# Hybrid pool and gated-DeltaNet block: 32x32 diagonal blocks inverted through powers of their 8x8 blocks and one joint of four, with the masking on GpSimd

## The diff under test

The inversion of the 32x32 blocks is rewritten. GpSimd masks the diagonal blocks of `NA`: their 8x8 blocks go to `Xq` (`blocks_of_8`), and what is left between the 8x8 blocks stays in place in `NA` (`blocks_between`). VectorE transposes the first. Six TensorE products (S1 to S6) replace the nine of levels 0 to 4: S1 to S3 make the 8x8 inverses as a product of (1 + N), (1 + N^2) and (1 + N^4), S4 to S6 the 32x32 ones in the same way from the blocks between. S2 and S5 multiply by a pair of matrices, 64 columns for 32. The masked copies of VectorE become additions and transposes (`blocks_step`). The copies of the four 32x32 inverses onto the diagonal of `Um` move from ScalarE to GpSimd (`diagonal`); those to `Th` stay on ScalarE (`half_diagonal`), and the first join no longer stands behind `Um`'s. ScalarE copies four products per chunk for seven, and no identity blocks. At the start GpSimd builds two masks in place of five. Two GpSimd orders change: `w_lo_sub(NM - 1)` goes ahead of `decay_weights(0)`, and behind the recurrence the roots of the output norm go ahead of the two `g_hi`/`g_lo` splits, which both wait for `s_y6`. The first feed-forward weight load also waits for the state product of chunk 5.

```diff
-            for lv in range(Q_LEVELS):
-                b = 1 << lv
-                m = lmask_p[:, lv, :].rearrange("p (a h r) -> p a h r", h=2, r=b)
-                o = one.rearrange("p (a h r) -> p a h r", h=2, r=b)
-                ch.link(g.affine_select(out=m, in_=o, compare_op=ALU.is_ge, fill=0.0, base=-b,
-                                        pattern=[[-2 * b, P // (2 * b)], [-2 * P, 2], [0, b]],
-                                        channel_multiplier=1))
-                ch.link(g.affine_select(out=m, in_=m, compare_op=ALU.is_ge, fill=0.0,
-                                        base=2 * b - 1,
-                                        pattern=[[2 * b, P // (2 * b)], [0, 2], [0, b]],
-                                        channel_multiplier=-1))
+            for i, r in enumerate((B8, Q)):
+                m, n = mask_p[:, i, :], P // r
+                mb = m.rearrange("p (a r) -> p a r", r=r)
+                ch.link(g.affine_select(out=mb, in_=one.rearrange("p (a r) -> p a r", r=r),
+                                        compare_op=ALU.is_ge, fill=0.0, base=0,
+                                        pattern=[[-r, n], [0, r]], channel_multiplier=1))
+                ch.link(g.affine_select(out=mb, in_=mb, compare_op=ALU.is_ge, fill=0.0, base=r - 1,
+                                        pattern=[[r, n], [0, r]], channel_multiplier=-1))
+                ch.link(g.affine_select(out=m, in_=m, compare_op=ALU.is_gt, fill=0.0, base=0,
+                                        pattern=[[1, P]], channel_multiplier=-1))
+            ch.link(g.tensor_tensor(mask_p[:, 1, :], mask_p[:, 1, :], mask_p[:, 0, :], ALU.subtract))
             for q in range(NQ):
                 r = quarter(q)
-                ch.link(g.tensor_copy(lmask[r, :, :], lmask_p[r, :, r]))
+                ch.link(g.tensor_copy(m8[r, :], mask_p[r, 0, r]))
+                ch.link(g.tensor_copy(moff[r, :], mask_p[r, 1, r]))
                 ch.link(g.tensor_copy(ident_q[r, :], ident[r, r]))
             g.memset(wpb[:, :, :], 0.0).then_inc(s_const, 1)
...
+            def masked_blocks(cc, dst, m, step):
+                for q in range(NQ):
+                    r = quarter(q)
+                    src = NA[POS[cc]][r, :, r]
+                    g.tensor_tensor(src if dst is None else dst[r, :, :], src,
+                                    m[r, :].unsqueeze(1).to_broadcast([Q, HEADS, Q]),
+                                    ALU.mult).then_inc(s_msk, 1)
+                pool.wait_ge(*masked(cc, step))
+
+            def blocks_of_8(cc):
+                pool.wait_ge(s_na, 2 * cc + 2)
+                masked_blocks(cc, Xq[POS[cc]], m8, 0)
+
+            def blocks_between(cc):
+                masked_blocks(cc, None, moff, 1)
+
+            def diagonal(cc):
+                pool.wait_ge(*ready(cc, S6 + 1))
+                pool.wait_ge(s_zero, min(cc + 1, RING))
+                for q in range(NQ):
+                    g.tensor_copy(Um[cc % RING][quarter(q), :, quarter(q)],
+                                  Uq[POS[cc]][quarter(q), :, :]).then_inc(s_um, 1)
+                pool.wait_ge(s_um, NQ * (cc + 1))
...
+            w_lo_sub(NM - 1)
             pool.wait_ge(s_ada_used, 4 * KT)
             decay_weights(0)
-            w_lo_sub(NM - 1)
             pool.wait_ge(s_rk, NCH // 2)
             pool.wait_ge(s_scr, 1)
             pool.wait_ge(s_pool_in, 1)
@@ -757,38 +795,63 @@
             decay(0)
             w_lo_sub(NM)
             rk_tri(1)
+            blocks_of_8(0)
+            decay(1)
             decay_weights(2)
-            decay(1)
             w_lo_sub(NM + 1)
+            rk_tri(2)
+            blocks_of_8(1)
+            decay(2)
+            pool.wait_ge(s_e, 2 * NB)
+            blocks_of_8(2)
+            for cc in BATCHES[0]:
+                blocks_between(cc)
             pool.wait_ge(s_proj, NM)
             for n in range(NB):
                 g.memset(Um[n][:, :, :], 0.0).then_inc(s_zero, 1)
-            rk_tri(2)
-            decay(2)
             decay_weights(3)
             w_lo_sub(NM + 2)
             rk_tri(3)
             w_lo_sub(NM + 3)
             decay(3)
             decay_weights(4)
+            pool.wait_ge(s_slg, 5)
+            for cc in BATCHES[0]:
+                diagonal(cc)
...
+            pool.wait_ge(s_e, 2 * 6)
+            for cc in BATCHES[1]:
+                blocks_of_8(cc)
             for n in range(NB, RING):
                 g.memset(Um[n][:, :, :], 0.0).then_inc(s_zero, 1)
-            g.memset(Sm[:, :, :], 0.0).then_inc(s_s, 2)
+            pool.wait_ge(s_zero, RING)
+            for cc in BATCHES[1]:
+                blocks_between(cc)
...
             d_lo_sub(0)
+            for gr in range(2):
+                r = slice(G3 * gr, G3 * gr + G3)
+                pool.wait_ge(s_oms, gr + 1)
+                g.tensor_tensor(oc[:, 1, r], oc[:, 0, r], mhalf[:, r], ALU.pow).then_inc(s_ort, 1)
+            pool.wait_ge(s_y6, 2)
             for h in range(G_POOL):
                 pool.wait_ge(s_gld[h], 16)
                 ch.link(g.tensor_copy(g_hi[h][:, :, :], g_raw[h][:, :, :]))
                 g.tensor_tensor(g_lo[h][:, :, :], g_raw[h][:, :, :], g_hi[h][:, :, :].bitcast(F32),
                                 ALU.subtract).then_inc(s_g0, 1)
-                if h == 0:
-                    for gr in range(2):
-                        r = slice(G3 * gr, G3 * gr + G3)
-                        pool.wait_ge(s_oms, gr + 1)
-                        g.tensor_tensor(oc[:, 1, r], oc[:, 0, r], mhalf[:, r],
-                                        ALU.pow).then_inc(s_ort, 1)
-                    pool.wait_ge(s_y6, 2)
             pool.wait_ge(s_h2ms, 1)
...
-            def level_x(cc, lv):
+            def step_copy(cc, step):
                 p, b = POS[cc], ps[:, bank(cc), :]
-                act.wait_ge(s_xmm, x_level(cc, lv))
-                if lv <= Q_LEVELS:
-                    dst, src = Xq[p][:, :, :], by_q(b)
+                act.wait_ge(*product(cc, (S1, S4, X5, X6)[step]))
+                if step == X6_COPY:
+                    dst, src = Xh[p][P // 2:, :, :], by_q(b, 2 * Q)[P // 2:]
                 else:
-                    dst, src = Xh[p][P // 2:, :, :], by_q(b, 2 * Q)[P // 2:]
+                    dst, src = Bq[p][:, 0] if step == P2_COPY else Xq[p][:, :, :], by_q(b)
                 a.activation(dst, src, ACT.Copy).then_inc(s_xc, 1)
 
-            def diagonal(cc):
-
-                p = POS[cc]
-                act.wait_ge(s_u, q_level(cc, Q_LEVELS - 1))
-                act.wait_ge(s_t, q_level(cc, Q_LEVELS - 1))
-                act.wait_ge(s_zero, min(cc + 1, RING))
+            def half_diagonal(cc):
+
+                act.wait_ge(*ready(cc, S6 + 1))
                 for q in range(2):
-                    a.activation(Th[p][quarter(q), :, quarter(q)], Tq[p][quarter(q), :, :],
-                                 ACT.Copy)
-                for q in range(NQ):
-                    last = a.activation(Um[cc % RING][quarter(q), :, quarter(q)],
-                                        Uq[p][quarter(q), :, :], ACT.Copy)
-                last.then_inc(s_um, 1)
+                    last = a.activation(Th[POS[cc]][quarter(q), :, quarter(q)],
+                                        Tq[POS[cc]][quarter(q), :, :], ACT.Copy)
+                last.then_inc(s_th, 1)
...
-            def new_blocks(cc, lv, src):
-                T, U = Tq[POS[cc]], Uq[POS[cc]]
-                masked(T, lv, src).then_inc(s_t, 1)
-                dve.wait_ge(s_t, q_level(cc, lv))
-                v.transpose(flat(U), flat(T)).then_inc(s_u, 1)
-
-            def level_t(cc, lv):
-                U, p, b = Um[cc % RING], POS[cc], ps[:, bank(cc), :]
-                if lv == 0:
-                    dve.wait_ge(s_xmm, x_level(cc, 0))
-                    dve.wait_ge(s_tid, cc + 1)
-                    if cc >= NB:
-                        dve.wait_ge(s_um, before_in(cc) + 1)
-                    new_blocks(cc, 0, by_q(b))
-                    return
-                dve.wait_ge(s_y, level(cc, lv))
-                if lv < Q_LEVELS:
-                    new_blocks(cc, lv, by_q(b[:, YC:]))
-                elif lv == Q_LEVELS:
-
-                    dve.wait_ge(s_zero, min(cc + 1, RING))
-                    v.tensor_copy(Th[p][quarter(1), :, quarter(0)], by_q(b[:, YC:])[quarter(1)])
-                    for q in (0, 2):
-                        last = v.tensor_copy(U[quarter(q), :, quarter(q + 1)],
-                                             by_q(b[:, YC:])[quarter(q)])
-                    last.then_inc(s_uh, 1)
+            def blocks_start(cc):
+
+                p = POS[cc]
+                T = Tq[p]
+                dve.wait_ge(*masked(cc, 0))
+                if cc >= NB:
+                    dve.wait_ge(s_um, NQ * (before_in(cc) + 1))
+                    dve.wait_ge(s_th, before_in(cc) + 1)
+                v.transpose(flat(T), flat(Xq[p])).then_inc(s_t[POS[cc]], 1)
```

(219 more changed lines are left out.)

169 lines of the change are left out of this document (74 added, 95 removed).

## The computation

```python
def chunk_gated_delta_rule(q, k, v, g, beta):       # 6 heads of 128
    ...
    decay = jnp.where(causal, jnp.exp(jnp.where(causal, gdiff, 0.0)), 0.0)
    kb = k * beta[..., None]
    lower = jnp.where(strict, jnp.einsum('bhnid,bhnjd->bhnij', kb, k) * decay, 0.0)
    eye = jnp.eye(CHUNK, dtype=jnp.float32)
    rhs = jnp.concatenate([v * beta[..., None], kb * jnp.exp(g)[..., None]], axis=-1)
    sol = lax.linalg.triangular_solve(eye + lower, rhs, left_side=True, lower=True,
                                      unit_diagonal=True)
    ...
    def step(state, inp):
        q_c, k_c, u_c, w_c, g_c, qk_c = inp
        v_new = u_c - jnp.einsum('bhik,bhkv->bhiv', w_c, state)
        o_c = (jnp.einsum('bhik,bhkv->bhiv', q_c * jnp.exp(g_c)[..., None], state)
               + jnp.einsum('bhij,bhjv->bhiv', qk_c, v_new))
        g_last = g_c[..., -1:]
        state = (state * jnp.exp(g_last)[..., None]
                 + jnp.einsum('bhik,bhiv->bhkv', k_c * jnp.exp(g_last - g_c)[..., None], v_new))
        return state, o_c

def reference(...):
    hn = modulate(rms_norm(h, norm_mix_gain[l]), sh_m, sc_m)      # sh, sc, gt: silu(c) @ w_ada
    u, qkv, z, b, a = jnp.split(hn @ w_in[l], splits, axis=-1)
    mix = jnp.concatenate([y_pool, y_gdn], axis=-1) @ w_out[l]
    h = h + gt_m * mix
    hn = modulate(rms_norm(h, norm_ffn_gain[l]), sh_f, sc_f)
    gate, up = jnp.split(hn @ w_gate_up[l], 2, axis=-1)
    h = h + gt_f * ((jax.nn.silu(gate) * up) @ w_down[l])
    return rms_norm(h, norm_final_gain)
```

## Baseline

| what | value |
|---|---|
| median of 3 runs | 609.19 us (608.45 to 617.26) |
| the profiled execution | 602.57 us |
| span of its slowest core (core 1) | 601.0 us |
| spans of the cores | 591.4 to 601.0 us |
| busy share: PE, DVE, ACT, POOL | 85%, 59%, 37%, 41% |
| chain that ended last, by engine | PE 53%, issue 12%, POOL 10%, DMA 10%, DVE 9%, ACT 5% |

### One profiled run, no edit

The page is one execution under the profiler, slowest core; times in us unless marked ns, Lnnn a source line. Parts: engine busy times, 40 slices in busy tenths (PEclk is TensorE's granted clock), DMA queues, the critical chain, the costliest instruction groups (busy, mean ns, idle before and its releaser), DMA issues.

```text
span 601.0 us, 15474 instructions; the slowest of 8 cores (591.4 to 601.0 us)
## 1 busy us (share of the span) xinstructions
PE 512.0 (85%) x6321; PEld 424.4 (71%) x6321; DVE 357.5 (59%) x583; ACT 221.1 (37%) x319; POOL 248.6 (41%) x144
## 2 busy tenths in 40 slices
PE   0989999999899996987697977888889679999983
PEld 0568678887677775886596876788777247787762
DVE  2588449568848787147356445556455359965643
ACT  4355241441420430531228012251144038566661
POOL 8864541330730667692522501300005700745572
PEclk9999979999799997867876679878999899999998
DMA  8989235245627762011000000000159847799930
GB/s 229 341 281 275 91 102 139 80 137 175 212 104 215 231 219 70 2 48 39 5 4 2 2 4 4 5 2 3 50 170 311 280 176 280 257 324 343 351 126 35
DMA packets 18377, 86.00 MB, mean 143 GB/s; under 512 B 2116, under 2 KB 2820, under 8 KB 13060
## 3 DMA queue, kind: packets, MB, share of 16 engines
q1 hardware_dynamic: 17312, 83.43, 42.0%
q10 hardware_dynamic: 772, 1.51, 0.8%
q0 software_dynamic: 224, 0.08, 0.1%
HBM read 84.49 MB, written 0.52 MB: 141 GB/s over the span
## 4 chain that ended last, share of the span: by engine, by line
PE 53%; issue 12%; POOL 10%; DMA 10%; DVE 9%; ACT 5%; SPq 0%; DVEq 0%; POOLq 0%; ACTq 0%
PE ps L1933 10%; PE ps L1857 10%; PE ps L1752 10%; DMA w_raw<-w_in 7%; PE ps L1798 4%; PE ps L2175 3%; PE ps L1718 2%; POOL d_lo L795 2%; POOL w_lo L699 2%; DMA g_raw<-w_gu 2%; PE ps L2135 2%; PE ps L1909 2%; DVE g_lo L1605 2%; PE ps L2202 2%; PE ps L2180 1%
## 5 line engine op out<-in xcount | busy, mean ns | idle before, releaser
L699 POOL TENSOR_TENSOR w_lo<-w_raw,w_hi 128x1024 fp32r<-128x1024 f32 x26 | 68.1, 2628 | 113.7 <-ACT w_hi L849 113.7
L795 POOL TENSOR_TENSOR d_lo<-d_raw,d_hi 128x2048 fp32r<-128x2048 f32 x11 | 56.0, 5100 | 112.9 <-ACT d_hi L969 112.9
L1605 DVE TENSOR_TENSOR g_lo<-g_raw,g_hi 128x2048 fp32r<-128x2048 f32 x20 | 55.5, 2804 | 21.1 <-ACT g_hi L964 21.1
L849 ACT ACTIVATE w_hi<-w_raw 128x1024 fp32r<-128x1024 f32 x26 | 27.4, 1057 | 97.4 <-DMA w_raw<-w_in 97.2
L1752 PE MATMUL ps<-hn_hi,w_lo 128*128 128x512 f32 x160 | 54.9, 425 | 1.9 <-POOL w_lo L699 1.9
L1752 PE MATMUL ps<-hn_lo,w_hi 128*128 128x512 f32 x160 | 51.7, 405 | 0.0
L1752 PE MATMUL ps<-hn_hi,w_hi 128*128 128x512 f32 x160 | 50.8, 399 | 0.0
L1257 DVE SCALAR_TENSOR_TENSOR ada_acc<-ada_w,cols,ada_acc 128x1024 f32<-128x1024 f32 x28 | 44.8, 1599 | 6.5 <-DMA ada_w<-w_ada 3.8
L1188 DVE SCALAR_TENSOR_TENSOR acc<-ps,cols,acc 128x1023 f32<-128x1023 f32 (+2 forms) x36 | 46.1, 1281 | 3.8
L964 ACT ACTIVATE g_hi<-g_raw 128x2048 fp32r<-128x2048 f32 x20 | 37.9, 1915 | 20.2 <-DMA g_raw<-w_gu 20.2
L732 POOL TENSOR_TENSOR Em<-Em,rkt 128x384 f32<-128x384 f32 x16 | 15.6, 998 | 71.0 <-ACT Em L898 71.0
(11 more groups left out here) (269 smaller groups left out, 1179.9 us busy)
## 6 DMA issues: line engine op xcount, KB each, us to landing
g_raw<-w_gu SPq DMA_DIRECT2D x22, 1024.0 KB, 11.3
ada_w<-w_ada SPq DMA_DIRECT2D x32, 512.0 KB, 5.0
w_raw<-w_in SPq DMA_DIRECT2D x26, 512.0 KB, 7.6
d_raw<-w_down SPq DMA_DIRECT2D x11, 1024.0 KB, 7.9
ada_mw<-w_adam SPq DMA_DIRECT2D x8, 1024.0 KB, 13.5
hn_f<-x_t SPq DMA_DIRECT2D x8, 512.0 KB, 10.4
wo<-w_out SPq DMA_DIRECT2D x1, 4096.0 KB, 16.0
gate_m<-b_ada ACTq DMA_DIRECT2D x1, 512.0 KB, 5.1
```

Of the source, the lines that this page charges most:

```text
L699: g.tensor_tensor(w_lo[slot(t)][:, :, :], w_raw[slot(t)][:, :, :], w_hi[slot(t)][:, :, :].bitcast(F32), ALU.subtract).then_inc(s_wlo, 1)
L795: g.tensor_tensor(d_lo[j % DS][:, :, :], d_raw[j % DS][:, :, :], d_hi[j % DS][:, :, :].bitcast(F32), ALU.subtract).then_inc(s_dlo, 1)
L849: a.activation(w_hi[slot(t)][:, :, :], w_raw[slot(t)][:, :, :], ACT.Copy).then_inc(s_whi, 1)
L1605: v.tensor_tensor(g_lo[h % GS][:, :, :], g_raw[h % GS][:, :, :], g_hi[h % GS][:, :, :].bitcast(F32), ALU.subtract).then_inc(s_glo, 1)
```

## On the chip

The kernel now needs 4.0% less time.

The changed kernel takes 582.58 us (median of 4 runs, 577.75 to 583.25), the kernel before 608.82 us in the same comparison (4 runs). The ratio is 0.9599, with a 95% interval of 0.9546 to 0.9651: 4.0% faster, or 24.4 us of the 609.19 us above, where 15 us had been forecast.

What follows compares the result with a forecast made beforehand. TensorE was taken to limit the recurrence, with idle hand-over time, and GpSimd to stand on the chain of waits at the start and behind it. Start 3, recurrence 9 and behind it 3 sum to 15 us: 594 us, between 584 and 604.

Steps and rivals of the forecast that it cites:

- TensorE's 24 saved products: Recurrence: 32x32 products of eight chunks fall from 72 to 48, saving 7 us of TensorE time, 5 us net.
- second columns of the paired ones: Recurrence: the second columns of 16 paired products give back about 2 us of the TensorE time saved.
- ScalarE's copies: Recurrence: copies to Um, 8.6 us for six chunks ahead of the last joins, leave ScalarE; perhaps 6 us stay saved.
- the start: Start of the kernel: GpSimd's shorter mask building saves 4 to 5 us; loads take over part, so 3 us.
- the order behind the recurrence: Behind the recurrence: the output root waited 2.97 us for GpSimd's split; the new order gives 3 us back.
- GpSimd's masks: Recurrence: masks, about 2 us a chunk by estimate, delay each batch's start by 1 to 2 us.
- the sum of 9 us for the recurrence: Recurrence: net saving of 9 us, after product savings, copies off the path and mask delays.
- The other side: Recurrence: GpSimd's small operations, some 40 us, delay each batch 5 us or more; with lower clock 622 us; slower's chance 0.05.

## Review

### Why the direction was right and the size wrong

**The main cause.** The change makes the kernel faster because TensorE issues 1152 fewer matmul records (5169 for 6321: 576 fp32 matmuls less, of two records each), each with its weight load, in a stretch whose length followed the number of its instructions. Issuing 24 products a second time, as many as the change took away, brought the kernel from 582.6 us back to 607.5 us, ratio 1.0008 to the kernel before. Issuing them a second time with one column in place of 32 did the same: 608.7 us, ratio 1.0067. Doubling the columns of 24 products at the same count cost nothing: 577.8 us beside 605.3 us of the kernel before. The recurrence took 210.9 us before, 186.8 us after, 215.1 and 216.5 us with the two kinds of added matmuls, and 187.5 us with the wider ones.

**The mechanism.** In a stretch of small matmuls the traces show one packet of 16 KB of instructions every 3 to 4 us, ten in 40 us of the kernel before. A packet holds about 124 matmul records with their weight loads (6321 of each in 51 packets). A run of 32x32 matmuls uses these up faster: on core 1 of the kernel before 137 records took 1.47 us. TensorE then sat idle in the middle of the product, for 2.12 us there and for 1.07 us in the next, for nothing that the profile names but "issue". All eight cores of the kernel before show the same: 131 such gaps of over 0.4 us in the recurrence, and nine in ten of them end 2.2 to 2.8 us after the latest instruction packet started; from the end of one gap to the end of the next it ran 120 to 127 records in 72 of 123 cases, and mostly a multiple of that in the others. The changed kernel has 71 such gaps, the one with the products issued twice 146. The number of packets on core 1 in the recurrence fell from 37 to 29.

That the count of matmuls with their weight loads sets the time is shown by the runs. That it does so through the loading of the packets is read from the traces, and no run here changed the loading rate by itself. It is not the whole of it: with the products issued twice, idle stretches of over 0.1 us behind 32x32 matmuls grew by 12.6 us (medians of eight cores), but the time from start to start of these matmuls grew by 13.8 us as well. Every added matmul also loaded its weights again, so the runs do not part the cost of a weight load from that of an instruction. The Trainium skill, "Advanced Engine Details and Errata", section "ISA Cache", says that instructions are cached in lines of 16 KB, 256 instructions each. The trace agrees on the size: 248 instructions for each 16 KB packet.

**The clock.** The granted clock in the recurrence rose with the change, from 0.81 to 0.85 in the median core. The 825 records of wider matmuls, the same in both kernels, took 9.6 us less of it (118.9 to 109.3 us), though 4.6 us more of idle time behind them took back half. The clock does not make the gain: at a granted clock of 0.80 or 0.81 the recurrence took 210.9, 210.9 and 214.2 us on three cores before, and 191.6 and 194.6 us on two cores after. Some 19 of the 24 us are there at the same clock. The rest goes with the clock, which followed the count: it was 0.81 again with the products issued twice.

**The term that was mis-sized.** The forecast priced TensorE's 24 saved products by their busy time. It took 1470 records busy for 19.1 us as 61 products of 24 records, 0.3 us each, and came to 7 us for 24 products, 5 us net of the second columns of the paired ones. An fp32 matmul is two records, so a product is 48 records and 0.62 us of busy time, twice as much. And the group's busy time was the wrong price: issued a second time with nothing else changed, a product cost 1.0 us. With that price the whole fall of the recurrence, 24.1 us, is the 24 products. The 2 us charged for the second columns of the pairs should be nothing, as doubling the columns of 24 other products was.

**ScalarE's copies.** The forecast gave 6 us for the copies onto the diagonal moving from ScalarE to GpSimd, because they were busy for 8.6 us ahead of the last joins. With the copies alone put back on ScalarE the kernel took 579.8 us, ratio 0.957 for 0.960: the move gives nothing measurable. The two errors, too little for the products and too much for the copies, partly cancelled. That is luck, and so is much of how near the forecast came: of its 15 us, 12 stood on the copies (6), the start (3) and the order behind the recurrence (3), and none of these three gave what was forecast.

**GpSimd's masks.** They were charged 1 to 2 us a batch, which for three batches is 3 to 6 us, while the sum of 9 us for the recurrence leaves room for 2. With half of them left out the time did not change by more than the spread (ratio 0.957, interval 0.947 to 0.967), and the first batch's first join came 0.8 us earlier, although in that batch they stand in the chain.

**The start.** The forecast gave 3 us for shorter mask building. GpSimd did reach its first DMA issue 8.4 us earlier on core 1 (12.99 for 21.36), then stood 6.85 us waiting for the sums of x, and the last input tile was ready 0.3 us earlier in the median. The chain of that stretch on core 1 is now a load of the modulation weights, 24.09 us long. What GpSimd saved went off the path.

**The two orders.** The split of the last projection weights ahead of the first decay weights was priced at nothing. The stretch from the last normalised input to the first key product became 4.7 us shorter with the change, and 7.5 us longer again with both orders put back, where the kernel took 587.7 us, ratio 0.9707. The order behind the recurrence was priced at 3 us and brought none: the root comes 2.2 us sooner than in the kernel before, but only 0.4 us sooner than in the changed kernel with the old order (medians of eight cores), and the second weight split now runs beside the gated addition, which VectorE takes 4.05 us for in place of 0.69 us. With the old order the time from the end of the recurrence to the end of the kernel was 2.6 us shorter (133.8 us for 136.4). The Trainium skill, "SBUF — State Buffer", section "Who interferes with whom", says that a VectorE instruction with two SBUF inputs contends with a GpSimd instruction that reads SBUF, that the shared port pair is an exclusive lock, and that the order of issue decides who blocks. By that rule the addition, issued second, ends only behind the subtraction, and the trace agrees: it began 1.0 us after the subtraction and ended 0.55 us behind its end.

**The other side.** The feared delay, GpSimd's small operations holding up every batch, did not come, though GpSimd's busy time in the recurrence rose from 58 to 107 us on core 1: the first batch's first join came 55.0 us after the first key product, for 68.9 us before (medians of eight cores).

**Not tested by itself.** The later first load of the feed-forward weights and the new order of TensorE's program in the recurrence had no run of their own.

### What to carry to other kernels

Where a stage runs many small matmuls, count TensorE's instructions and look at the instruction queue: if its packets come at an even spacing and TensorE shows "issue" gaps in the middle of a product, a saved instruction can be worth more than its busy time (1.0 us a product here, for 0.62), and wider matmuls at the same count can be free, as they were from 32 to 64 columns here. Count records against the program before dividing a group's busy time by them. Before moving a large GpSimd operation, look at which VectorE instruction with two SBUF inputs it will then run beside.

### What the runs showed of the hardware that was not expected

- 1152 more TensorE matmul records with one column each, and their weight loads, cost 26 us (582.6 to 608.7 us), 23 ns a record, and as much as with 32 columns (607.5 us).
- In runs of 32x32 fp32 matmuls TensorE stopped in the middle of a product, often 123 to 126 records after the last stop, for 1.1 us in the median, and went on 2.2 to 2.8 us after a 16 KB instruction packet had started (131 gaps of over 0.4 us on the eight cores of the kernel before).
- An fp32 matmul left two records, 384 for 192 issued.
- Doubling the columns of 24 products of 24 matmuls, from 32 to 64, cost nothing (ratio 0.955 to the kernel before, for 0.960).
- A VectorE addition of 128x512 took 4.05 us beside a GpSimd subtraction and 0.69 us otherwise, on all eight cores.
